# Modulation mat-vec moved from TensorE to VectorE and spread over all layers, loops written out, orders changed in three layers

### Which function is being tuned?

```python
# both later layers: 2 x (2048 x 6144) weights for one vector c
mod = jax.nn.silu(c) @ ada_w[layer] + ada_b[layer]
shift, scale, gate = jnp.split(mod, 3, axis=-1)
h = x * (1.0 + scale) + shift
...
y = mixer(h, ...)                                   # state-space, then dilated attention
x = _layer_norm(DEEPNORM_ALPHA * x + (1.0 + gate) * y, ln_g, ln_b)
```

### Which lines change?

The modulation slots are no longer split and no longer go to TensorE. VectorE multiplies the raw weights by silu(c) and adds them up over the 16 row blocks of a column pair, four linked operations of 128x256 after a tile (`ada_half`), 768 in all; two matmuls with a column of ones then sum over the partitions into the spare columns of the tile's PSUM bank (`mod_columns`), and VectorE reads them when it takes that tile. A list of loads (`LOADS`) puts the 96 slots into other places: 12 in each of the four output and gate layers, one in each attention head, two in each latent pair, two in each dilated head. All loops over heads, pairs and tiles are written out, so addresses are constants. In the latent pair the two square tiles and the small steps between them come in another order; in the recurrence each group slot comes one tile later and its split one step earlier; in the state-space layer the modulated input is made in the last gate layer, tile by tile, and the softplus steps and the turn lie within the first group. The scaling of h moves from GpSimd to ScalarE, in quarters.

```diff
+def _ada_begins():
+    ple = lambda at: [at + 1 + n for n in range(0, DT, 2)] + [at + 17, at + 19, at + 26, at + 28]
+    out = [8 * n + 1 for n in range(A_HEADS)] + ple(64)
+    out += [107 + 4 * n + m for n in range(B_PAIRS) for m in (2, 3)] + ple(139) + ple(209)
+    return out + [243 + 8 * n + 1 for n in range(A_HEADS)] + ple(307) + [454 + 10 * n + m for n in range(DIL_HEADS) for m in (0, 8)]
...
-        def mod_slot(m, fresh=False):
-            w = slot()
...
-            for b in range(8):
...
-                pe.matmul(g, ada_hl[:, k], w_hi[w][:, cols], start=b == 0, stop=False)
-                last = pe.matmul(g, ada_hz[:, k], w_lo[w][:, cols], start=False, stop=b == 7)
...
+        def mod_columns(accs, fresh=False):
+            q = c.next("mod") - 1
+            pe.wait_ge(ada_used, 2 * q + 2)
             pe.wait_ge(tile_taken, c.at("tile", 0 if fresh else -1))
+            a = accs[q % len(accs)]
             for e in range(2):
-                last = pe.matmul(g[:, e:e + 1], acc[0:2, e * P:(e + 1) * P], K("ones", 1, rows=2), start=True, stop=True)
+                last = pe.matmul(G[c.bank][:, SEQ + e:SEQ + e + 1], a[:, e * P:(e + 1) * P], K("ones", 1), start=True, stop=True)
+            last.then_inc(ada_done, 1)
...
-                if j % 2 == 0:
-                    mod_slot(j // 2)
-                if j in (3, 7):
-                    mod_columns()
+                if j == 4 and odd:
+                    mod_columns([acc[:]])
...
+        def ada_half(accs, half):
+            n = c.k["ada"]
+            q, e, at = n // 2, n % 2, ADA_AT[n]
+            a = accs[q % len(accs)]
...
+            for b in range(4 * half, 4 * half + 4):
+                w, s = raw[at % RAW][:, b * SEQ:(b + 1) * SEQ], c_silu[:, 8 * e + b:8 * e + b + 1]
+                if e == 0 and b == 0:
+                    link(dve.tensor_scalar(a, w, s, None, MUL))
+                elif b < 7:
+                    link(dve.scalar_tensor_tensor(a, w, s, a, MUL, ADD))
+                else:
+                    dve.scalar_tensor_tensor(a, w, s, a, MUL, ADD).then_inc(ada_used, 1)
+                    dve.wait_ge(ada_used, c.next("ada"))
...
         def out_and_gates(layer, x, y):
-            with c.loop(dve, "outs", 0, 4) as i:
+            for i in range(0, 4):
...
                     tail(n, x, vec[:, bass.ds(i * 4 + (a + j), 1)])
+                    ada_half(ple_acc, j % 2)
...
                     finish(j)
+                    if j < 4:
+                        ada_half(ple_acc, j % 2)
...
         def layer_s():
             square_tiles(p_hi, p_lo, arriving=DT)
-            turn([s_dt[:, 0:P], s_dt[:, P:SEQ], s_ac[:, 0:P], s_ac[:, P:SEQ]], dt_ready, 1)
-            s_group(False)
+            s_group(False, first=True)
...
-            act.wait_ge(mod_ready, 1)
-            modulated(p_hi, 0)
...
-            pool.wait_ge(mod_x, 1)
-            pool.tensor_scalar(h[:], h[:], DEEPNORM_ALPHA, None, MUL).then_inc(scaled_h, 1)
```

More of the change, by code:

```diff
@@ L69 @@
 PER_LOOP = {
[L70 to L97, removed]
 }
 def _c_order():
-    order = [("in", n) for n in range(5)] + [("group", 0)] + [("in", n) for n in range(5, 9)] + [("group", 1)]
@@ L118, with _main_slots, _ada_slots @@
 C_AT = {g: C_ORDER.index(("group", g)) for g in range(4)}
+def _main_slots():
+    heads = lambda at: [at + 12 * n + m for n in range(A_HEADS) for m in (0, 2, 3, 5, 6, 8, 9, 11)]
+    out = heads(0) + list(range(96, 139)) + [139 + m for m in range(1, 8 * B_PAIRS, 2)] + list(range(203, C_FIRST))
+    out += [C_FIRST + _c_slot(*at) for at in C_ORDER] + list(range(C_FIRST + len(C_ORDER), 307))
+    return out + heads(307) + list(range(403, 640))
+def _ada_slots():
+    return ([12 * n + m for n in range(A_HEADS) for m in (1, 4, 7, 10)] + [139 + m for m in range(0, 8 * B_PAIRS, 2)]
+            + [307 + 12 * n + m for n in range(A_HEADS) for m in (1, 4, 7, 10)])
+def _ada_begins():
[3 more added lines that the diff above has]
+    return out + [243 + 8 * n + 1 for n in range(A_HEADS)] + ple(307) + [454 + 10 * n + m for n in range(DIL_HEADS) for m in (0, 8)]
+ADA_BEGINS = _ada_begins()
+MAIN_AT, ADA_AT, LOADS = [], [], []
+for _n, _at in enumerate(_main_slots()):
+    MAIN_AT.append(len(LOADS))
+    LOADS.append(("main", _n, _at))
+    if _n - 2 in ADA_BEGINS:
+        ADA_AT.append(len(LOADS))
+        LOADS.append(("ada", len(ADA_AT) - 1, _ada_slots()[len(ADA_AT) - 1]))
 A_SLOTS = 8 * A_HEADS
@@ L341, in _program @@
     d_gz, d_zc = cos_a, sin_a
+    ple_acc = [view((2 + n) * SEQ, SEQ) for n in range(2)]
+    d_acc = [view((21 + n) * SEQ, SEQ) for n in range(2)]
     block = ctx.enter_context(nc.Block())
@@ L352, in _ @@
         sp.dma_start(h[:], t["x"]).then_inc(h_in, 16)
[L353 to L371, removed]
+        for n, (_, _, at) in enumerate(LOADS):
+            if n >= RAW:
+                kind, k, _ = LOADS[n - RAW]
+                if kind == "main":
+                    sp.wait_ge(lo_ready, 2 * k + 2)
+                else:
+                    sp.wait_ge(ada_used, k + 1)
+            sp.dma_start(raw[n % RAW][:], t["slots"][at]).then_inc(landed[n % RAW], 16)
         sp.wait_ge(out_ready, 1)
@@ L507, in gates @@
             c.next("res", 10)
-            with c.loop(pe, "gates", 0, 2):
-                for _ in range(4):
-                    square_tiles(hi, lo)
+            for n in range(8):
+                square_tiles(hi, lo)
+                if n == 5:
+                    mod_columns(ple_acc)
         def out_and_gates(y, x, fresh=False):
@@ L516, in out_and_gates @@
                 square_tiles(*y, arriving=1 if n == 0 else 0)
-            with c.loop(pe, "outs", 1, 4):
-                for _ in range(4):
-                    square_tiles(*y)
+            for n in range(4, DT):
+                square_tiles(*y)
+                if n in (5, 9, 13):
+                    mod_columns(ple_acc)
             gates(*x)
@@ L570, in a_head @@
                     c.next("score_read", 2)
-                if j % 2 == 0:
-                    mod_slot(j // 2)
-                if j in (3, 7):
-                    mod_columns()
+                if j == 4 and odd:
+                    mod_columns([acc[:]])
         def layer_a(x, y):
             hi, lo = x
-            a_head(hi, lo, False, True)
-            with c.loop(pe, "a_heads", 1, A_HEADS):
-                a_head(hi, lo, True, False)
+            a_head(hi, lo, False, True, False)
+            for n in range(1, A_HEADS):
+                a_head(hi, lo, True, False, n % 2 == 1)
             pe.wait_ge(p_ready, c.next("p"))
@@ L596, in b_pair @@
             c.bank = 0
-            mod_slot(0, fresh=True)
             w = slot()
             for n in range(3):
[L600 to L604, removed]
+                tile(w, range(4 * n, 4 * n + 4), c_hi, c_lo, range(4), fresh=n == 0)
             w = slot()
@@ L607, in b_pair @@
                 tile(w, range(4 * n, 4 * n + 4), c_hi, c_lo, range(4, 8))
+                if n == 1:
+                    norm_pair(K("avg_128"), [bsq[:, 0], bsq[:, 1]])
             norm(K("avg_64"), [bsq[:, 2]], sq_head, c.next("sq_head"))
             if prev:
+                b_turn_weights()
+                mod_columns([acc[:]])
+            square_tiles(hi, lo)
+            if prev:
                 b_mix()
-            mod_columns()
-            mod_slot(2)
             rotate(bq[:, 2], K("swap_64"), 3)
             norm_pair(K("avg_128"), [bsk[:, 0], bsk[:, 1]])
+            turn([bv[:, s, n * P:(n + 1) * P] for s in range(2) for n in range(2)], tile_taken, c.at("tile", -1))
             square_tiles(hi, lo)
-            turn([bv[:, s, n * P:(n + 1) * P] for s in range(2) for n in range(2)], tile_taken, c.at("tile", -1))
-            mod_slot(3)
-            square_tiles(hi, lo)
-            mod_columns()
             pe.wait_ge(roped, c.next("roped"))
@@ L664, in layer_b @@
             b_pair(hi, lo, False)
-            with c.loop(pe, "b_pairs", 1, B_PAIRS - 1):
+            for _ in range(1, B_PAIRS - 1):
                 b_pair(hi, lo, True)
@@ L743, in s_group @@
                 square_tiles(p_hi, p_lo)
+                if first and n == 3:
+                    s_turn_steps()
                 if prev and 1 <= j <= 4:
@@ L783, in layer_s @@
             square_tiles(p_hi, p_lo, arriving=DT)
-            turn([s_dt[:, 0:P], s_dt[:, P:SEQ], s_ac[:, 0:P], s_ac[:, P:SEQ]], dt_ready, 1)
-            s_group(False)
+            s_group(False, first=True)
             s_group(True)
-            with c.loop(pe, "s_pairs", 1, S_PAIRS):
+            for _ in range(1, S_PAIRS):
                 s_group(True)
@@ L836, in d_head @@
                     d_turn_values(n)
+                if prev and n == 2:
+                    mod_columns(d_acc)
                 if prev and n == 3:
@@ L847, in layer_d @@
             d_head(False, first=True)
-            d_head(True)
-            with c.loop(pe, "d_pairs", 1, DIL_HEADS // 2):
-                d_head(True)
```

(141 more changed lines are left out.)

162 lines of the change are left out of this document (69 added, 93 removed).

### What does the profiler show before the change?

One profiled execution on the slowest core, in us unless ns is written; L12 is line 12 of the kernel. 1 busy time (PEld: TensorE's weight loads), 2 busy tenths in 40 slices (PEclk: granted clock), 3 DMA queues, 4 the chain that ended last, 5 costly groups with the idle time before them and its releaser, 6 DMA issues.

```text
span 4063.5 us, 79092 instructions
## 1 busy us (share of the span) xinstructions
PE 3769.4 (93%) x29682; PEld 3598.8 (89%) x29682; DVE 2757.6 (68%) x4179; ACT 2095.7 (52%) x3218; POOL 594.7 (15%) x564
## 2 busy tenths in 40 slices
PE   7999999988899988999999999799999967999997
PEld 6999999977789988999999999798888957999996
DVE  6677766666666877676767765787778766554555
ACT  5555545555555667565555545454444443343442
POOL 1011012100002201131101112232222130100000
PEclk9999999999999999999999999899999988999998
DMA  5555545454445544455555545344443422444442
GB/s 220 192 205 197 206 168 185 172 185 174 168 161 178 189 146 146 176 183 204 198 195 202 201 168 184 118 153 156 143 150 146 156 104 89 152 171 156 166 160 90
DMA packets 93586, 681.73 MB, mean 168 GB/s; under 512 B 10400, under 2 KB 10528, under 8 KB 11168
## 3 DMA queue, kind: packets, MB, share of 16 engines
q1 hardware_dynamic: 92880, 676.75, 46.3%
q0 software_dynamic: 464, 1.64, 0.1%
HBM read 676.25 MB, written 2.10 MB: 167 GB/s over the span
## 4 chain that ended last, share of the span: by engine, by line
PE 68%; DVE 15%; issue 7%; ACT 7%; POOL 2%; DVEq 1%; ACTq 0%; DMA 0%; POOLq 0%; SPq 0%
PE g L403 19%; PE g L405 19%; PE g L404 19%; DVE w_lo L1398 5%; ACT w_hi L899 3%; POOL scratch L2177 1%; PE norm_bank L416 1%; PE g L463 1%; PE g L462 1%; DVE scratch L1884 1%; PE turn_bank L442 1%; PE g L475 1%; PE rope_bank L435 0%; PE score_bank L628 0%; PE score_bank L627 0%
## 5 line engine op out<-in xcount | busy, mean ns | idle before, releaser
L1398 DVE TENSOR_TENSOR w_lo<-w_raw,w_hi 128x1024 fp32r<-128x1024 f32 x1280 | 1582.5, 1241 | 796.2 <-ACT w_hi L899 788.5
L899 ACT ACTIVATE w_hi<-w_raw 128x1024 fp32r<-128x1024 f32 x1280 | 1327.1, 1053 | 1226.3 <-PE g L405 1179.3
L403 PE MATMUL g<-p_hi,w_hi 128*128 128x256 f32 x4624 | 1337.6, 289 | 37.4 <-DVE p_lo L1428 11.5
L404 PE MATMUL g<-p_lo,w_hi 128*128 128x256 f32 x4624 | 1316.8, 285 | 0.0
L405 PE MATMUL g<-p_hi,w_lo 128*128 128x256 f32 x4624 | 1316.2, 285 | 0.0
L403 PE MATMUL g<-q_hi,w_hi 128*128 128x256 f32 x3472 | 998.6, 288 | 40.7 <-DVE q_lo L1958 14.8
L404 PE MATMUL g<-q_lo,w_hi 128*128 128x256 f32 x3472 | 986.7, 284 | 0.0
L405 PE MATMUL g<-q_hi,w_lo 128*128 128x256 f32 x3472 | 986.6, 284 | 0.0
L403 PEld LDWEIGHTS g<-p_hi,w_hi 128*128 128x128 f32 x4624 | 894.9, 194 | 52.1 <-issue 21.2
L404 PEld LDWEIGHTS g<-p_lo,w_hi 128*128 128x128 f32 x4624 | 896.3, 194 | 0.9
L405 PEld LDWEIGHTS g<-p_hi,w_lo 128*128 128x128 f32 x4624 | 895.7, 194 | 0.0
(11 more groups left out here) (393 smaller groups left out, 3989.8 us busy)
## 6 DMA issues: line engine op xcount, KB each, us to landing
w_raw<-in_slots SPq DMA_DIRECT2D x640, 1024.0 KB, 4.8
h<-in_x SPq DMA_DIRECT2D x1, 2048.0 KB, 11.0
out_h<-h SPq DMA_DIRECT2D x1, 2048.0 KB, 6.3
sq<-in_p POOLq DMA_DIRECT2D x4, 256.0 KB, 2.9
con<-in_consts SPq DMA_DIRECT2D x1, 878.0 KB, 5.4
scratch<-in_distance POOLq DMA_DIRECT2D x1, 576.0 KB, 4.2
vec<-in_vecs SPq DMA_DIRECT2D x1, 383.0 KB, 3.2
scratch<-in_positions SPq DMA_DIRECT2D x1, 128.0 KB, 6.4
```

The costliest lines, as they stand in the source:

```text
L403: pe.matmul(g, wh, hi[:, k], start=n == 0, stop=False)
L404: pe.matmul(g, wh, lo[:, k], start=False, stop=False)
L899: act.activation(w_hi[k % SPLIT][:, cols], raw[k % RAW][:, cols], ACT.Copy).then_inc(hi_ready, 1)
L1398: dve.tensor_tensor(w_lo[k % SPLIT][:, cols], raw[k % RAW][:, cols], w_hi[k % SPLIT][:, cols], SUB).then_inc(lo_ready, 1)
```

### How long did it take before?

| | before |
|---|---|
| median of 3 runs | 4066.45 us (4063.25 to 4067.36) |
| profiled execution, its own time | 4065.25 us |
| its span | 4063.5 us |
| PE busy | 3769.4 us, 93%, 29682 matmuls |
| DVE busy | 2757.6 us, 68% |
| ACT busy | 2095.7 us, 52% |
| POOL busy | 594.7 us, 15% |
| chain that ended last | PE 68%, DVE 15%, issue 7%, ACT 7%, POOL 2% |
| DMA | 681.73 MB, mean 168 GB/s |
| mean granted TensorE clock | 0.97 |

### What was expected?

TensorE was taken to bound the attention heads and output layers. Savings of 184 + 30 + 25 + 20 + 10 less 40 us made 229 us, giving 3837 us; with loops and constant addresses 3820 us was likeliest, between 3735 and 3910.

### Did it help?

Faster: a run takes 6.5% less time than it did.

The changed kernel takes 3801.7 us (median of 4 runs, 3800.76 to 3805.33); the kernel before took 4064.85 us beside it (4 runs). The ratio is 0.9353, with a 95% interval of 0.9342 to 0.9364: 263 us saved. The forecast was 3820 us, 3735 to 3910.

The account below looks back on a forecast made before the run.

Parts of the forecast that it names:

- The heads: 16 attention heads: 153 us saved in all, from 1024 modulation matmuls at 0.12 us each plus 30 us of TensorE's waits.
- the 30 us: Attention heads: of roughly 45 us lost to modulation slots and column sums waiting for VectorE, 30 us come back.
- The latent pairs: Latent pairs: 61 us of TensorE's matmul time and 25 us of waits saved; a pair falls from 46 to 36 us.
- VectorE's share: Four output and gate layers: VectorE's added linked operations cost 40 us, part hidden by running ahead two slots.
- a draw: Output tiles: VectorE's work with links, 5.9 us, about equals the 5.75 us that a tile lasts.
- a gate tile would take 6.7 us: Gate tiles: 0.86 us more VectorE work than an output tile, so 6.7 us each, in 32 tiles.
- The rival by which each product takes 0.931 us: Output and gate tiles: slow products make 96 tiles 2.2 us longer (210 us); kernel about 4090 us; chance of slower 0.04.
- the rival's other condition: Whole program: written out, it adds over 40 us of issue gaps; part of the slower case, chance 0.04.
- Written-out loops: All loops: writing them out is near neutral, with a little back from constant addresses.
- The step from 3837 to 3820 us: Whole kernel: from the sum of terms to the likeliest time, 17 us for written-out loops and constant addresses.
- The recurrence: Recurrence stage: 10 us saved.
- The state-space start: State-space start: loses a quarter of its 100 us before the change; 20 us come back.

Follow-up runs that it names:

- run 608: Not a run's label: 608 is the count of matmuls TensorE had run in 100 us of the latent pairs, before 14 of 16 modulation matmuls were left out.

### Why the time fell by 263 us, and how far the prediction had the reasons

The main cause is TensorE's own time: it had been busy for 93% of the span, and with 1536 matmuls fewer it lost 210 us of busy time (3769.4 to 3559.9 us), and 55 us of idle time with it. That the forecast of 3820 us came so near the 3801.7 us measured is in part luck: several steps of its sum missed, and their errors went in opposite directions.

**The heads: right in size, not in its reasons.** The prediction gave the 16 attention heads 153 us in all: 1024 modulation matmuls at 0.12 us each, and 30 us of TensorE's waits for these slots. The heads gave about 146: from the start to the first output tile 559.0 us became 484.5 (-74.5), and the second set, once its own layer's 17 us of extra gate time are set aside, gave some 72.

The waits gave next to nothing. In the first set TensorE's busy time fell from 525.1 to 452.7 us and its idle time only from 33.9 to 31.8; with the modulation slots gone the pace is still 796 matmuls in 100 us, for 791 before. What stood in for the 30 us is that more matmuls went than were counted (561 and not 512 in that set, as most of the short ones that turn the sums into columns moved to other stages), each worth 0.13 us and not 0.12.

Nor is TensorE's time the only limit there. With 14 of 16 modulation matmuls left out and the slots still split, the heads of one layer gave 10 us, not 54, and TensorE waited for the split and for VectorE's takes. With only the split left out they gave 1.4 us, and TensorE stayed full. Two limits stood side by side, TensorE's pace and the passage of each slot through ScalarE, VectorE and two buffers. **The main cause of the saving in the heads is that the modulation slots left both at once; neither alone paid.** The sum held because the change did take both. It also took away VectorE's takes of the modulation rows and three of four modulation loads in a head; a kernel without the matmuls and the split, and otherwise unchanged, was not run.

**The latent pairs: under-sized, and without the condition that they rest on.** The prediction gave them 61 us of TensorE's time and 25 us of waits, because VectorE's work would stay the same. They gave 109 us: TensorE's busy time in that layer fell by 80 us and its idle time by 29. But the prediction took the modulation matmuls for time that comes back once they are gone, and did not price the order of the small steps at all. In these pairs the matmuls had filled waits of TensorE. With 14 of 16 of them left out, the layer became 43 us longer, and TensorE's waits in 250 us of it for VectorE's weighing and scaling grew from 10.0 and 6.8 us to 18.9 and 14.9. With the whole change made but the old order of the steps put back, these waits were 20.0 and 21.0 us and the layer took 434.7 us, only 19 less than before; the new order, which has neither wait, gives the other 90 us. That is its worth with the slots gone; the order alone, in the kernel before, was not tried.

**VectorE's share: under-sized.** The charge of 40 us for four output and gate layers came out at about 69, 16 to 18 us a layer. That an output tile would be a draw was right (97.0 us from the first output tile to the first gate tile with the products and with most of them left out, 95.9 before). That a gate tile would take 6.7 us was wrong: it took 7.8. The sum counted work alone, and half a us too much of it (6.2 us were measured); it left out the 1.55 us that VectorE stands waiting for the sigmoid of the same tile, with the products in line behind it. With the products put ahead of that wait the gate tile took some 7.0 us and the kernel 3761 us, 41 us less; with 624 of the 768 products left out the kernel took 3723 us.

The rival by which each product takes 0.931 us, as another operation does beside GpSimd's work, did not happen: the products took 0.490 us on average in these layers and 0.516 us elsewhere. Its mechanism shows where it can. Of the 720 products that multiply and add, 55 had GpSimd at work beside them for over half of their time and took 0.66 us on average; the others took 0.48 us. Nor did the written-out program add gaps, the rival's other condition: it saved time, as the next step says.

**Written-out loops: "near neutral" was wrong.** The step from 3837 to 3820 us left 17 us for them and the constant addresses; written out alone they gave 28 us, nearly all in the state-space layer (871.5 to 850.3 us) and the dilated heads (514.9 to 507.6). In the state-space layer the two groups on either side of the place where the loop turns held 7.0 us in which TensorE's weight loads waited for nothing that the profile shows, 4.1 us of it in one wait between them; written out, 1.0 us is left, and a turn went from 200.7 to 191.1 us. The Trainium skill's page "Runtime: NRT & Kernel Launch", section "Instruction fetch mechanics", says that a taken branch to code outside the prefetched window stalls the fetch, and that this is one reason why kernels prefer full unrolling. The trace agrees in the state-space loop, as far as a wait at the turn goes; that the fetch was its cause no run shows. In the loop of the attention heads writing out gave nothing. A turn holds 998 matmuls and weight loads there, 1872 in the dilated heads and 2936 in the state-space layer; whether the length of a turn is the reason was not tried.

**Small terms.** The recurrence gave 18 us (10 forecast). The state-space start gave about 31 (20 forecast): its stage fell by 13 us although the output and gate tiles in it grew by some 18. The end of the state-space layer gave 8.5 us, from the last projection to the first dilated tile (103.1 to 94.6), which was not forecast; what of these three comes from which edit was not tried apart.

### What carries over to other kernels?

When an engine is full, look for the limit right behind it before pricing what is taken off it at its pace: here work had to leave TensorE and the split together to be worth 74 us in a layer's heads, and each part alone was worth 10 or 1. Where an engine waits in a chain, ask what fills its waits: work taken off it there may give nothing back until the small steps are put in another order (19 us with the old order here, 109 with the new one). Work given to an engine that is three quarters busy can cost most where it stands in line behind that engine's own waits; put ahead of such a wait, the same four operations cost 41 us less in all.

### What did the runs show of the hardware that was not expected?

Fewer matmuls made a stage longer. With 14 of 16 modulation matmuls left out, the latent layer went from 454.8 to 497.9 us, and in a stretch of its pairs TensorE ran 443 matmuls in 100 us where it had run 608, at a mean granted clock of 0.76 instead of 0.94, which means that more of the stretch lay at 1.2 instead of 2.4 GHz. Over the whole program the granted clock was 0.953 instead of 0.972. The Trainium skill's page "TensorE: Matmul & The Clock Gate", section "Part 1: The HAM clock gate", says that the clock is set by how busy the array has been of late. The trace agrees in direction, the stretch with the more idle array having the lower clock. Of the 43 us, TensorE's idle time in the layer makes 38 (55.9 to 94.2 us). Its busy time did not fall but rose by 5 us (398.9 to 403.7), although 448 matmuls were gone; at 0.12 us each they are some 54 us, so by this estimate the lower clock took back about 59 us of busy time. How much of the longer waits is itself due to the lower clock was not told apart.

The same showed with the old order of the small steps put back into the changed kernel: for the same matmuls TensorE was busy 354.3 us in the latent layer instead of 321.1, at a granted clock of 0.87 instead of 0.97.
